# Four batches of an expert sum placed further ahead in TensorE's order

## The diff under test

Batches 12 to 15 of tile 0's first sum are moved in TensorE's list; the other three engines' lists and all code stay as they were. Ranges such as `v_batch.0.0.0:2` are only written out. Cut to the moved steps (the lines are wrapped anew, so the diff shows unmoved steps too):

```diff
-v_batch.0.0.10 dn_t.1.0.6 v_batch.0.0.11 dn_w.1.0 value.1.2 a_turn.1.3 dn_v.1.0 value.1.3 dn_t.1.1.1 score.2.0
-dn_o.1.0 v_batch.0.0.12 dn_s.1.0 v_batch.0.0.13 dn_decay.2.0 dn_p.1.1.2 dn_scores.2.0 dn_t.1.1.2 dn_p.1.1.3 a_turn.2.0
-score.2.1 dn_t.2.0.0 v_batch.0.0.14 dn_t.1.1.3 dn_p.1.1.4 value.2.0 dn_p.2.0.1 score.2.2 a_turn.2.1 v_batch.0.0.15
...
+dn_t.1.1.0 v_batch.0.0.9 dn_t.1.0.5 dn_p.1.0.6 dn_p.1.1.1 v_batch.0.0.10 dn_t.1.0.6 v_batch.0.0.11 dn_w.1.0 value.1.2
+v_batch.0.0.12 a_turn.1.3 dn_v.1.0 value.1.3 v_batch.0.0.13 dn_t.1.1.1 score.2.0 dn_o.1.0 v_batch.0.0.14 dn_s.1.0
+dn_decay.2.0 v_batch.0.0.15 dn_p.1.1.2 dn_scores.2.0 dn_t.1.1.2 dn_p.1.1.3 a_turn.2.0 score.2.1 dn_t.2.0.0 dn_t.1.1.3
```

More of the change, by code:

```diff
@@ L226 @@
 qk_turn.1 dn_t.2.1.5 token.2.1 dn_decay.1.0 dn_p.2.1.6 token.3.2 token.3.1 dn_t.2.1.6 token.2.2 dn_scores.1.0 dn_w.2.1
[L227 to L230, removed]
@@ L231 @@
-v_batch.0.0.10 dn_t.1.0.6 v_batch.0.0.11 dn_w.1.0 value.1.2 a_turn.1.3 dn_v.1.0 value.1.3 dn_t.1.1.1 score.2.0
-dn_o.1.0 v_batch.0.0.12 dn_s.1.0 v_batch.0.0.13 dn_decay.2.0 dn_p.1.1.2 dn_scores.2.0 dn_t.1.1.2 dn_p.1.1.3 a_turn.2.0
-score.2.1 dn_t.2.0.0 v_batch.0.0.14 dn_t.1.1.3 dn_p.1.1.4 value.2.0 dn_p.2.0.1 score.2.2 a_turn.2.1 v_batch.0.0.15
-dn_t.1.1.4 value.2.1 score.2.3 dn_p.1.1.5 a_turn.2.2 dn_t.2.0.1 dn_p.2.0.2 dn_t.1.1.5 dn_p.1.1.6 dn_t.2.0.2 dn_t.1.1.6
-dn_p.2.0.3 value.2.2 dn_w.1.1 gate.0.1.1 dn_t.2.0.3 dn_v.1.1 dn_p.2.0.4 dn_o.1.1 a_turn.2.3 value.2.3 dn_t.2.0.4
@@ L236 @@
[L236 to L240, removed]
@@ L241 @@
-v_batch.0.1.9 query.3.1 v_batch.0.1.10 query.3.2 v_batch.0.1.11 query_rest.3.2 v_batch.0.1.12:16 query_rest.3.1
-key_score.2.2 key_score.3.1 expert_rows.1.0 gate.1.0.1 coef.1.0 v_batch.1.0.0:5 key_score.3.2 h_turn.2
-v_batch.1.0.5:16 v_slot.1.64:77 gate.1.1.0 v_slot.1.77:110 gate.1.1.1 v_slot.1.110:128 v_slot.2.0:126 v_last.2
+dn_t.1.0.0 dn_v.2.1 coef.0.0 dn_p.1.0.1 v_batch.0.0.0 v_batch.0.0.1 dn_o.2.1 da_turn.1 dn_t.1.0.1 v_batch.0.0.2
+v_batch.0.0.3 dn_p.1.0.2 da_turn.2 dn_s.2.1 dn_t.1.0.2 score.1.0 dn_p.1.0.3 v_batch.0.0.4 v_batch.0.0.5
@@ new lines @@
+expert_rows.0.1 score.1.1 dn_decay.1.1 a_turn.1.0 dn_t.1.0.3 v_batch.0.0.6 dn_scores.1.1 value.1.0 a_turn.1.1
+score.1.2 v_batch.0.0.7 dn_p.1.0.4 value.1.1 score.1.3 v_batch.0.0.8 gate.0.1.0 dn_t.1.0.4 a_turn.1.2 dn_p.1.0.5
+dn_t.1.1.0 v_batch.0.0.9 dn_t.1.0.5 dn_p.1.0.6 dn_p.1.1.1 v_batch.0.0.10 dn_t.1.0.6 v_batch.0.0.11 dn_w.1.0 value.1.2
+v_batch.0.0.12 a_turn.1.3 dn_v.1.0 value.1.3 v_batch.0.0.13 dn_t.1.1.1 score.2.0 dn_o.1.0 v_batch.0.0.14 dn_s.1.0
+dn_decay.2.0 v_batch.0.0.15 dn_p.1.1.2 dn_scores.2.0 dn_t.1.1.2 dn_p.1.1.3 a_turn.2.0 score.2.1 dn_t.2.0.0 dn_t.1.1.3
@@ new lines @@
+dn_p.1.1.4 value.2.0 dn_p.2.0.1 score.2.2 a_turn.2.1 dn_t.1.1.4 value.2.1 score.2.3 dn_p.1.1.5 a_turn.2.2 dn_t.2.0.1
+dn_p.2.0.2 dn_t.1.1.5 dn_p.1.1.6 dn_t.2.0.2 dn_t.1.1.6 dn_p.2.0.3 value.2.2 dn_w.1.1 gate.0.1.1 dn_t.2.0.3 dn_v.1.1
+dn_p.2.0.4 dn_o.1.1 a_turn.2.3 value.2.3 dn_t.2.0.4 dn_p.2.0.5 o_turn.1 dn_t.2.0.5 dn_p.2.0.6 w_out.1.0 w_out_rest.1.0
+dn_t.2.0.6 w_out.1.1 dn_w.2.0 w_out_rest.1.1 dn_v.2.0 dn_o.2.0 x_turn.1.1 o_turn.2 h_turn.1 w_out.2.0 w_out_rest.2.0
+w_out.2.1 w_out_rest.2.1 query.0.1 query_rest.0.1 query.1.1 coef.0.1 v_batch.0.1.0:2 query_rest.1.1 key_score.0.1
@@ new lines @@
+x_turn.1.2 v_batch.0.1.2 key_score.1.1 v_batch.0.1.3 query.0.2 query_rest.0.2 query.1.2 query_rest.1.2 v_batch.0.1.4
+key_score.0.2 v_batch.0.1.5:7 query.2.1 query_rest.2.1 v_batch.0.1.7 key_score.1.2 query.2.2 key_score.2.1
+query_rest.2.2 v_batch.0.1.8 gate.1.0.0 v_batch.0.1.9 query.3.1 v_batch.0.1.10 query.3.2 v_batch.0.1.11 query_rest.3.2
+v_batch.0.1.12:16 query_rest.3.1 key_score.2.2 key_score.3.1 expert_rows.1.0 gate.1.0.1 coef.1.0 v_batch.1.0.0:5
+key_score.3.2 h_turn.2 v_batch.1.0.5:16 v_slot.1.64:77 gate.1.1.0 v_slot.1.77:110 gate.1.1.1 v_slot.1.110:128
@@ L244 @@
+v_slot.2.0:126 v_last.2
 """,
```

## The program it belongs to

```python
def peer(h, w_pq, sub_keys, expert_u, expert_v):
    ...
    act = jnp.einsum('td,nd->tn', hf, expert_u)
    a_sel = jnp.take_along_axis(act, eidx, axis=1)
    coef = (gates * jax.nn.gelu(a_sel, approximate=False)).astype(h.dtype)
    dense = jnp.zeros((T, N_EXPERTS), h.dtype).at[jnp.arange(T)[:, None], eidx].add(coef)
    return (dense @ expert_v).reshape(B, S, D)
```

## The kernel as it stood

| | before |
|---|---|
| time, median of 3 runs | 1314.84 us (1314.69 to 1315.99) |
| the profiled execution: time, span | 1308.87 us, 1307.1 us |
| TensorE busy | 999.9 us (77%) |
| VectorE busy | 876.1 us (67%) |
| GpSimd busy | 562.6 us (43%) |
| DMA moved | 492.57 MB, mean 377 GB/s |
| TensorE's mean granted clock | 0.923 |

### One profiled run, no edit

The page is one execution under the profiler, slowest core; times in us unless marked ns, Lnnn a source line. Parts: engine busy times, 40 slices in busy tenths (PEclk is TensorE's granted clock), DMA queues, the critical chain, the costliest instruction groups (busy, mean ns, idle before and its releaser), DMA issues.

```text
span 1307.1 us, 15197 instructions
## 1 busy us (share of the span) xinstructions
PE 999.9 (77%) x5204; PEld 590.7 (45%) x5204; DVE 876.1 (67%) x2295; ACT 295.0 (23%) x760; POOL 562.6 (43%) x599
## 2 busy tenths in 40 slices
PE   7899989989899996899800354678777777776776
PEld 5756788854567784577400011223233222222322
DVE  0546349999973889627599900996779666666665
ACT  2563324621544553132000020010020000100001
POOL 0010104146577456556777677234333433333331
PEclk9899999999899997899955678799998999999999
DMA  9988349889999799999999999999999999999995
GB/s 386 362 322 323 154 153 353 332 287 407 348 409 408 273 399 405 399 401 401 409 409 410 403 406 412 389 423 421 421 422 420 421 422 421 421 421 422 421 422 234
DMA packets 96684, 492.57 MB, mean 377 GB/s; under 512 B 10720, under 2 KB 11616, under 8 KB 68192
## 3 DMA queue, kind: packets, MB, share of 16 engines
q0 software_dynamic: 83840, 404.26, 77.1%
q1 hardware_dynamic: 12768, 87.33, 16.8%
HBM read 488.93 MB, written 2.62 MB: 376 GB/s over the span
## 4 chain that ended last, share of the span: by engine, by line
DMA 28%; PE 25%; DVE 14%; POOL 7%; issue 4%; ACT 1%; POOLq 0%; DVEq 0%; ACTq 0%
PE bank L1295 25%; DMA wring<-in_euv,consts 21%; DVE big L2164 5%; POOL big L860 4%; DMA big<-in_eu,consts 2%; DVE wring L2164 2%; DMA big<-in_ev,consts 1%; DMA big<-in_eu,idx 1%; DVE W L2188 1%; DMA big<-in_euv,consts 1%; DVE extra L2164 1%; DMA extra<-in_ev,rowT 1%; POOL extra L860 1%; POOL big L849 1%; PE bank L1301 1%
## 5 line engine op out<-in xcount | busy, mean ns | idle before, releaser
L1295 PE MATMUL bank<-big,W 128*32 128x512 f32 (+1 forms) x932 | 302.1, 657 | 89.8 <-DVE W L2188 56.9
L2164 DVE CUSTOM_DVE_ANT_0 big<-big,hnow 128x1024 f32<-128x1024 f32 x226 | 270.4, 1217 | 79.1 <-DMA big<-in_euv,consts 63.8
L1295 PE MATMUL bank<-wring,W 128*128 128x512 f32 (+1 forms) x456 | 176.3, 625 | 68.4 <-DVE W L2188 67.0
L1295 PEld LDWEIGHTS bank<-big,W 128*32 128x32 f32 (+1 forms) x932 | 104.1, 156 | 256.5 <-issue 248.8
L2164 DVE CUSTOM_DVE_ANT_0 wring<-wring,hnow 128x1024 f32<-128x1024 f32 x90 | 108.9, 1219 | 112.4 <-DMA wring<-in_euv,consts 112.2
L870 POOL DMA_INDIRECT big<-in_euv,consts x113 | 107.3, 950 | 150.2 <-PE bank L1295 143.2
L860 POOL DMA_INDIRECT big<-in_ev,rowT x119 | 113.1, 950 | 67.3 <-issue 37.4
L1295 PEld LDWEIGHTS bank<-wring,W 128*128 128x128 f32 (+1 forms) x456 | 65.1, 173 | 167.6 <-issue 166.2
L870 POOL DMA_INDIRECT wring<-in_euv,consts x76 | 72.3, 952 | 139.0 <-PE bank L1295 132.8
L1295 PE MATMUL bank<-big 128*128 128x128 f32 (+1 forms) x1056 | 116.2, 266 | 8.2 <-DVE big L1925 4.3
L1295 PEld LDWEIGHTS bank<-big 128*128 128x128 f32 (+1 forms) x1056 | 106.7, 179 | 24.0 <-issue 11.1
(11 more groups left out here) (364 smaller groups left out, 1504.7 us busy)
## 6 DMA issues: line engine op xcount, KB each, us to landing
wring<-in_wch SPq DMA_DIRECT2D x23, 2048.0 KB, 11.0
big<-in_wch SPq DMA_DIRECT2D x4, 1536.0 KB, 14.0
dn_tok<-in_wch SPq DMA_DIRECT2D x4, 1536.0 KB, 11.0
tok<-in_wch SPq DMA_DIRECT2D x6, 768.0 KB, 8.0
z<-in_wch SPq DMA_DIRECT2D x6, 512.0 KB, 10.8
gate<-in_wch SPq DMA_DIRECT2D x6, 512.0 KB, 12.4
tok<-in_wch SPq DMA_DIRECT2D x4, 512.0 KB, 15.1
extra<-in_wch SPq DMA_DIRECT2D x4, 512.0 KB, 12.8
```

The lines of the kernel that those rows point to most:

```text
L1295: return nc.tensor.matmul(out, lhsT, rhs, start=first, stop=last)
L2164: V.tensor_tensor_reduce(u, u, hnow[:, :], 1.0, 0.0, ALU.mult, ALU.add, coef[t % 2][:, n:n + 1]).then_inc(dot_ready, 1)
```

## On the chip

| | before | after |
|---|---|---|
| time, median of 12 runs each | 1313.99 us | 1316.58 us |
| the profiled execution: span | 1307.1 us | 1314.6 us |
| first dot of the second half, after batch 8 began | 42.90 us | 48.95 us |
| gather of slot 90's u row, after batch 8 began | 74.33 us | 78.96 us |

What follows compares the result with a forecast made beforehand. The prediction took DMA engines to bound the kernel from about 390 us. Of 9.6 us lost transfer time little would survive, the hole mostly moving to before the dots; about 3 us gained gave 1311.5 us, range 1306 to 1317.5.

Steps and rivals of the forecast that it cites:

- DMA engines bound the kernel and lost 9.6 us there: From about 390 us DMA engines bound the kernel; two stretches around the moved batches lose 9.6 us of transfer time.
- the gathers go out sooner and the hole moves to before the dots: Gathers for the dots' second half go out some 10 us sooner, then wait for VectorE's dots; little of 9.6 us survives.
- a batch costs its 1.92 us wherever it stands: On TensorE, busy there without a break, the four moved batches at 1.92 us each add nothing to its sum.
- only the two batches newly ahead of score.2.1 delay the dots, 3.8 us: Two batches more stand ahead of score.2.1, which the first dot's predecessor needs: 2 x 1.92 = 3.8 us later at first.
- small gaps of VectorE regain part of it: Part of the 3.8 us delay ahead of the dots is regained from small gaps of VectorE; no size given.
- about 3 us are gained from the wait for a row at 488 us: VectorE's wait of 3.06 us for a row at 488 us goes, about 3 us gained in all.
- The way to the other side: DeltaNet and score steps' 3.8 us delay is not regained on VectorE: 1318.5 us; slower by over 0.2% had chance 0.22.

## Afterwards

### Why the prediction was wrong

The main cause: the moved batches were put ahead of a chain of steps from TensorE over ScalarE and VectorE back to TensorE that decides when VectorE can start the second half of tile 0's dots. Counted from a mark ahead of the moved steps, the first dot came 6.05 us later and the gather of slot 90, which waits for a dot, 4.63 us later, and the kernel lost 3.4 us. With TensorE's new order kept and the early gathers held back, the kernel was 4.9 us slower than before; with the four batches thinned to 0.25 us each in the new order, the first dot was not late (0.67 us sooner than in the kernel before) and the kernel 3.8 us faster. Four such thin batches in the old order gave 2.8 us, so the loss is bound to the TensorE time that was moved ahead and not to the sooner gathers.

- **That DMA engines bound the kernel and lost 9.6 us there**: this held as far as the runs show. 332 instead of 345 GB/s over 75 us is 2.4 us more lost, close to the 3.4 us of the kernel, and in five of the six other changed kernels the same sum gives the time to within 0.7 us.
- **That the gathers go out sooner and the hole moves to before the dots**: right. GpSimd's waits for TensorE of 4.92, 4.48 and 4.07 us became waits for the dots of 5.11, 2.59 and 11.25 us, and the u rows went out 4.6 to 12.5 us sooner (forecast: some 10).
- **That a batch costs its 1.92 us wherever it stands, since TensorE is busy without a break**: this is the first step that failed. In the old order batches 12 and 13 filled TensorE's wait for ScalarE's square root and VectorE's operand of dn_decay.2.0, and about half of their time was free: thinned there by 3.3 us, they let dn_decay.2.0 start only 1.75 us sooner. With the batches ahead of dn_t.1.1.1, ScalarE and VectorE got their inputs 4 us later, and TensorE idled 1.69, 1.16 and 0.58 us. A busy share of 100% showed that no gap was left, not that none could be made.
- **That only the two batches newly ahead of score.2.1 delay the dots, 3.8 us**: undersized. These two, 14 and 15, added 3.7 us, but 12 and 13 were put at nothing. Moved alone, they made the first dot 2.33 us late and the kernel 2.4 us slower, though they stood ahead of score.2.1 before too; what counted was their place against dn_t.1.1.1 and dn_o.1.0. All four make 6.05 us.
- **That small gaps of VectorE regain part of it, so that the gain of about 3 us stands without a charge for the rest**: this is the second step that failed, and it turned the sign: with no term for the delay that its own working had found, the sum stayed a gain whatever the delay's size. Only 1.4 of the 6.05 us were regained up to the gather of slot 90 (4.63 us late), with batches 12 and 13 moved alone none of 2.33 us, and these kernels lost 3.4 and 2.4 us. VectorE was busy 29.82 of the 30 us in which the new hole stands.
- **That about 3 us are gained from the wait for a row at 488 us**: oversized and outweighed. The wait fell from 3.06 to 1.43 us, but the dot behind it came 4.1 us later. What the sooner gathers are worth is not settled: where they all went out sooner the kernels were 1.2 to 1.8 us faster than the lateness of slot 90's gather alone would give, but so was, by 1.2 us, one without them, and the direct comparison (4.9 against 3.4 us slower, with and without holding them) has overlapping intervals.
- The way to the other side that I had named, a delay that outlives the hole on a nearly full VectorE with 1318.5 us, is what happened; I gave it too little weight and 1.9 us too much time.

### What to carry to other kernels

An engine that is busy without a gap in an in-order list may owe that to filler work standing in the right place: before moving a step ahead, ask which wait it covers where it stands, and which chain over other engines starts behind its new place. A delay that the working finds needs its price in the sum: here 1.4 of 6.05 us were regained. Filling a hole in the transfers is worth only as much as the consumer that frees the next buffers is early; if that consumer comes later by the same move, the hole returns deeper. Count each trace from a mark ahead of the change: here 3.5 of 7.5 us between two profiled executions had arisen before it.

### What the runs showed of the hardware

A batch is eight matmuls with 32 output partitions each (two records each), four side by side. Leaving seven out shortened it only from 1.92 to 1.04 us, since the four that share a place in time start within 0.02 us of each other; narrowing the one left from 512 to 32 columns brought it to 0.25 us. The Trainium skill says of this, on the page "TensorE: Matmul & The Clock Gate", section "Part 3: Packing small matmuls — row/col tiling", that matmuls on different tiles of the array run at the same time. The trace agrees: after's batch 13 has them at 427.56, 427.57 and 427.58 us.

TensorE's granted clock was 1.00 around dn_decay.2.0 in seven of the eight traces, with waits ahead of it of up to 2.08 us. In the one with the four batches thinned in the old order, the clock was 0.53 from 437 to 439 us and 0.62 from 439 to 441 us, near the lower of its two levels (1.2 and 2.4 GHz), after 2 us in which TensorE had been busy 0.47 us; two groups of eight matmuls took 1.95 and 1.91 us there, 1.16 and 1.06 us in the kernel before.
